# Hybrid decoder step: value pages of the decode batches issued from GpSimd's queue instead of SyncE's

### What does this kernel compute?

```python
k_split = ka_all.reshape(b, s_len, H_A, 2, DH_A)
s1 = jnp.einsum('bqhd,bshd->bhqs', a1, k1) * scale      # a1, k1: first halves of the heads
s2 = jnp.einsum('bqhd,bshd->bhqs', a2, k2) * scale
pr = jax.nn.softmax(s1, axis=-1) - lam * jax.nn.softmax(s2, axis=-1)
out = jnp.einsum('bhqs,bshd->bqhd', pr, v)              # v: 32 value pages and the new row
# group B only, for the selection of its positions:
rel = jax.nn.relu(jnp.einsum('bqhd,bsd->bqhs', qqi, ki))
```

### Which lines change?

The function `value_page` moves from SyncE's program to GpSimd's. Its wait for a free buffer, its load of the page number into a register and its DMA go along. On SyncE it stood in front of the index and key page of step p; on GpSimd it stands at the end of step u, behind the index product and the gate steps, by the same table `VLOAD` (step 0: page 0, ..., step 4: page 3, ..., step 7: pages 6 and 7, from step 12 on page u+1).

```diff
@@ SyncE
-                def value_page(b, v):
-                    vv = b * (NPG + 1) + v
-                    if vv >= 3:
-                        sp.wait_ge(v_free, vv - 2)
-                    if v < NPG:
-                        page = sp.value_load(ptab[0:1, b * NPG + v:b * NPG + v + 1], min_val=0, max_val=POOL - 1)
-                        sp.dma_start(ring_v[vv % 3], cv[ds(page, 1), :, :].rearrange("o p d -> (o p) d")).then_inc(v_rdy[vv % 3], 16)
-                    else:
-                        sp.dma_start(ring_v[vv % 3][0:1, :], zs_d[b:b + 1, VA:VA + 1024]).then_inc(v_rdy[vv % 3], 16)
...
                         for v in VLOAD[p]:
                             if v == 17:
                                 half(2 * c + 3)
-                            if it >= 1:
-                                value_page(it - 1, v)
@@ GpSimd
+                def value_page(b, v):
+                    vv = b * (NPG + 1) + v
+                    if vv >= 3:
+                        pool.wait_ge(v_free, vv - 2)
+                    if v < NPG:
+                        page = pool.value_load(ptab[0:1, b * NPG + v:b * NPG + v + 1], min_val=0, max_val=POOL - 1)
+                        pool.dma_start(ring_v[vv % 3], cv[ds(page, 1), :, :].rearrange("o p d -> (o p) d")).then_inc(v_rdy[vv % 3], 16)
+                    else:
+                        pool.dma_start(ring_v[vv % 3][0:1, :], zs_d[b:b + 1, VA:VA + 1024]).then_inc(v_rdy[vv % 3], 16)
...
                         if it >= 1 and u in (8, 10):
                             gate(it - 1, (u - 8) // 2)
+                        if it >= 1:
+                            for v in VLOAD[u]:
+                                value_page(it - 1, v)
```

### Where does the old version spend its time?

The page is one execution under the profiler, slowest core; times in us unless marked ns, Lnnn a source line. Parts: engine busy times, 40 slices in busy tenths (PEclk is TensorE's granted clock), DMA queues, the critical chain, the costliest instruction groups (busy, mean ns, idle before and its releaser), DMA issues. The chain is left out here.

```text
span 3884.0 us, 51115 instructions
## 1 busy us (share of the span) xinstructions
PE 3462.2 (89%) x19443; PEld 2731.1 (70%) x19473; DVE 1499.6 (39%) x2854; ACT 845.5 (22%) x1870; POOL 511.6 (13%) x464
## 2 busy tenths in 40 slices
PE   5979999999998988997186899899889999999999
PEld 3667677777776666775133777777768888788887
DVE  2037777777767777622562111111100002311111
ACT  4011344444421212121001122222210002200000
POOL 0002333333332323300003000000000000000000
PEclk9989999999999999998597899999999999999999
DMA  9775677776776756743002011110310111210102
GB/s 343 247 216 147 225 238 255 230 256 222 255 232 216 223 202 219 243 143 104 0 1 65 22 28 39 42 29 6 130 53 24 43 38 62 92 49 24 49 24 87
DMA packets 357958, 497.61 MB, mean 128 GB/s; under 512 B 59793, under 2 KB 280234, under 8 KB 356578
## 3 DMA queue, kind: packets, MB, share of 16 engines
q1 hardware_dynamic: 353440, 486.12, 39.1%
q0 software_dynamic: 1536, 4.20, 0.4%
q10 hardware_dynamic: 2770, 4.46, 0.3%
HBM read 466.81 MB, written 27.90 MB: 127 GB/s over the span
## 5 line engine op out<-in xcount | busy, mean ns | idle before, releaser
L1155 PE MATMUL Z<-W,hT 128*128 128x256 f32 x4608 | 1073.7, 389 | 3.0 <-PEq L116 3.0
L1155 PEld LDWEIGHTS Z<-W,hT 128*128 128x128 f32 x4608 | 869.3, 193 | 210.5 <-issue 97.7
L2079 PE MATMUL Z<-W,hT 128*128 128x256 f32 x2048 | 455.7, 381 | 4.3 <-PE DB L2090 2.3
L2012 PE MATMUL Z<-W,hT 128*128 128x256 f32 x2048 | 446.5, 380 | 1.3 <-ACT small L2141 1.3
L2079 PEld LDWEIGHTS Z<-W,hT 128*128 128x128 f32 x2048 | 390.2, 191 | 61.0 <-issue 7.8
L2012 PEld LDWEIGHTS Z<-W,hT 128*128 128x128 f32 x2048 | 389.2, 191 | 57.2 <-issue 4.6
L781 POOL TENSOR_TENSOR big<-big,qib 128x256 f32<-128x256 f32 x256 | 232.8, 927 | 874.6 <-DMA big<-in_cache_idx_k_dram 718.6
L928 DVE TENSOR_REDUCE page_sc<-big 128x16 f32<-128x1024 f32 x256 | 309.5, 1209 | 1.2 <-POOL big L785 0.6
L917 DVE TENSOR_TENSOR big<-big,qb 128x1024 f32<-128x1024 f32 x192 | 258.5, 1347 | 63.7 <-DMA qb<-zs_d 45.9
L1715 PE MATMUL Z<-W,hT 128*128 128x256 f32 x896 | 210.1, 395 | 0.0
L1715 PE MATMUL DB<-W,hT 128*128 128x256 f32 x896 | 198.8, 380 | 0.0
(11 more groups left out here) (483 smaller groups left out, 3457.0 us busy)
## 6 DMA issues: line engine op xcount, KB each, us to landing
big<-in_cache_diff_k_dram SPq DMA_DIRECT2D x256, 512.0 KB, 4.5
big<-in_cache_diff_v_dram SPq DMA_DIRECT2D x256, 512.0 KB, 5.0
W<-in_w_in_dram SPq DMA_DIRECT2D x27, 2048.0 KB, 10.0
W<-in_w_in_dram SPq DMA_DIRECT2D x72, 512.0 KB, 7.1
W<-in_w_in_dram SPq DMA_DIRECT2D x16, 1024.0 KB, 7.2
W<-in_w_out_dram SPq DMA_DIRECT2D x8, 2048.0 KB, 12.3
W<-in_w_ple_gate_dram SPq DMA_DIRECT2D x8, 2048.0 KB, 8.2
big<-in_cache_idx_k_dram SPq DMA_DIRECT2D x256, 32.0 KB, 4.1
```

The lines of the kernel that those rows point to most:

```text
L1155: mm = pe.matmul(Z[b][:, 0:CW], hT[:, 8 * f + k, n * P:(n + 1) * P], Wr[:, q % 3, k, :], start=(f == 0 and k == 0), stop=(f == 1 and k == 7))
L2012: mm = pe.matmul(Z[t % 2][:, 0:CW], hT[:, k, t * P:(t + 1) * P], W[:, s, k, :], start=(k == 0), stop=(k == KT - 1))
L2079: pe.matmul(Z[b][:, 0:CW], hT[:, k, t * P:(t + 1) * P], W[:, 1 - s, k, :], start=(k == 0), stop=(k == KT - 1))
```

### What were the times without the change?

| | before |
|---|---|
| time, median of 3 | 3878.92 us |
| the profiled execution: its time, its span | 3885.66 us, 3884.0 us |
| PE busy | 3462.2 us (89%) |
| DVE busy | 1499.6 us (39%) |
| ACT busy | 845.5 us (22%) |
| POOL busy | 511.6 us (13%) |
| mean granted TensorE clock | 0.945 |
| value page, issue to landing, median of 256 | 5.0 us |
| index page, issue to landing, median of 256 | 4.1 us |

### Faster or slower?

The kernel now needs 20.6% more time.

The changed kernel takes 4680.55 us (median of 4 runs, 4677.0 to 4685.74); the kernel before, run beside it, 3881.77 us. The ratio is 1.2058, with a 95% interval of 1.2037 to 1.2079: 799 us slower.

What follows compares the result with a forecast made beforehand. TensorE was taken to set the pace in the decode batches, with value pages barely holding it up. 3879 us plus 808 for stalls, minus 60 for vanished waits, plus 75 for the clock gave about 4700 us, range 4450 to 4900.

Steps and rivals of the forecast that it cites:

- The place, not the amount, decides: GpSimd's index-product bursts: a tile's first value page hangs on that tile's own scores, leaving no slack; before, 9 us ahead.
- The dearest step, 49 stalls of 16.5 us, 808 us: TensorE waiting for the first value page in 7 tiles times 7 iterations: 49 x 16.5 = 808 us.
- Tile 0 escapes: First tile of an iteration: it wants its value pages late and probably has no stall; nothing was added for it.
- Existing waits that vanish, 60 us: Waits already in the kernel that vanish behind the new stall, giving back about 60 us.
- The clock, 75 us: TensorE's granted clock: idle gaps lower it, costing 1 to 2 us a tile, 75 us in all.
- The sum: Whole kernel: 3879 + 808 - 60 + 75, about 4700 us.
- The way to the other side: SyncE, freed of value waits, brings index pages early, GpSimd stays a tile ahead: near 3870 us; chance of faster 0.03.

### Why was the prediction right?

The kernel became 799 us slower, 3881.77 to 4680.55 us. The main cause, in one sentence: each tile's first value page was issued behind an index product that cannot start before that tile's own scores are done, so TensorE stood still 14.6 us in each of 49 tiles (717 of the 752.7 us that it waited for value pages). Forecast were 4700 us, between 4450 and 4900. Step by step:

**The place, not the amount, decides: right.** The forecast followed the chain scores, maxima, key sum, key page, index page, product, value page and found no slack. The trace after the change shows these steps one behind the other in 14.9 us, and three runs back them. With the pages issued by GpSimd four steps sooner the kernel took 3928.93 us. With them back on SyncE but held until the same products it took 4811.7 us. With the value pages left on GpSimd where the change put them and only the index pages moved forward it took 4313.53 us.

**The dearest step, 49 stalls of 16.5 us, 808 us: the count right, the size 13% too large.** 49 waits of over 12 us were measured, 14.6 us in the mean, 717 us. Each of the four pieces that the forecast added up for one tile was smaller in the mean of the 49: from the end of the scores to GpSimd's first product 8.6 us (forecast 9.4), that product 0.7 (1.0, a third of three), from its end to the start of the issue 0.9 (1.5 for register load and issue, a guess that no row priced), from the issue to TensorE's start 4.4 (5.0, the median landing before). That the landing was shorter because there was less other traffic (the share of busy DMA engines in the stage fell from 0.72 to 0.45) is not shown.

**Tile 0 escapes: nearly.** It was priced at nothing, and pays 35.5 us in the seven iterations, in 14 waits of up to 5.1 us.

**Existing waits that vanish, 60 us: right.** 59.5 us went: a matmul's wait for VectorE's combined exponents (38.6 us), and two for VectorE's scaling of the prompt attention's output (`kiT`, 12.2 and 8.7 us).

**The clock, 75 us: right in kind, too small.** TensorE's busy time grew by 101.7 us for the same instructions, as the granted clock of the stage fell from 0.98 to 0.79. In one wait of 15 us, in which TensorE stood still, the grant averaged 0.59, in the ten us behind it 0.78, and in the ten after that 1.00. The first two are means over two levels: late in the wait and in the first products behind it the grant was 0.50, which is 1.2 GHz, and 1.00 is 2.4 GHz. Eight value products took 1.03 in place of 0.61 us, the 32 products behind them 8.92 in place of 7.17 us: 2.2 us in this tile, and 101.7 us over 49 stalls is 2.1. The windows of that tile (start and end, length; busy us of TensorE, its weight loads, VectorE, ScalarE, GpSimd; clock, DMA share, GB/s):

```profile
1096.50:1111.78 15.28, 0.37 (x6) 0.11 (x2) 11.66 (x17) 4.07 (x12) 4.63 (x6) 0.59 0.51 146
1103.00:1105.00 2.00, 0.00 (x0) 0.00 (x0) 1.30 (x2) 0.00 (x0) 0.00 (x0) 0.50 0.90 317
1111.78:1122.00 10.22, 10.22 (x44) 7.84 (x44) 0.14 (x1) 0.00 (x0) 3.21 (x4) 0.78 0.44 145
1113.00:1115.00 2.00, 2.00 (x5) 1.59 (x6) 0.00 (x0) 0.00 (x0) 1.98 (x4) 0.50 0.51 115
1122.00:1132.23 10.23, 10.12 (x65) 7.24 (x64) 0.84 (x5) 4.65 (x9) 0.00 (x0) 1.00 0.75 218
```

The Trainium skill, "TensorE: Matmul & The Clock Gate", section "HAM oscillation — how this bites in real kernels", describes this pattern: a DMA wait inside each tile lets the clock fall, and each tile starts cold. The trace agrees, with 0.50 late in the wait and still 0.50 in the first products behind it.

**The sum: near, and in part by luck.** A stall cost 14.6 us of standing still and some 2.1 us of slower work. Against the profiled executions (791 us longer; the sum had 823) the stalls were set 91 us too high (808 for 717), tile 0 31 us too low (nothing, for 35.5 less the 4.2 us of waits before), the clock 27 us too low (75 for 101.7). The last two made up for 58 of the 91 us. The place of the loss and the count of stalls were reasoned; that the wrong sizes nearly cancel is luck.

**The way to the other side, that SyncE without value waits would keep GpSimd a tile ahead (3870 us): it didn't happen.** SyncE was still held by the key buffers, hence by VectorE's key sum: in the attention stage it waited for these sums 1301.7 us (442.6 before), and the last index page of the tile traced went out 5.5 us after that tile's scores ended.

### What carries over to other kernels?

A DMA issue that moves to another engine's program inherits everything that this program has waited for. Before moving it, follow the instruction it will stand behind back to its own sources; if the engine that needs the data is among them in the same tile, the whole chain becomes a stall, however cheap the issue (0.58 us here). And if such a move is wanted, put the issue far enough forward that nothing it stands behind belongs to the tile that wants the data: the same queue with the issues four steps sooner, a tile ahead, lost 1.2% in place of 20.6%. Make sure that the step it moves to is itself done early: behind the last product of the tile before, which often came late itself, the pages cost 3.2%.

### What did the hardware show?

Issued from GpSimd, a page of 512 KB landed 4.7 us (median; 3.5 to 8.5) after its issue, against 5.0 us (3.4 to 7.4; the 176 pages whose landing the trace has) from SyncE in the kernel before. The DMA engines were less busy in the first case (0.45 of the attention stage, 0.72 before). With the pages issued by GpSimd four steps sooner they were as busy as before (0.72 in both), and the median was again 4.7 us (3.5 to 9.2). An issue held GpSimd for 0.58 us and SyncE's queue for 0.33 us. So for transfers of this size GpSimd's queue showed no slower landing; what it costs is 0.25 us more of the issuing engine.

The Trainium skill, "DMA: Bandwidth & Descriptors", section "Anatomy of one DMA — SWDGE (gpsimd) path", gives for one transfer from GpSimd's queue 2.0 us plus the bytes at 436 GB/s, an estimate of 3.2 us for 512 KB. The shortest landing in the trace, 3.5 us, is near it; the median is above. Key pages and weights were in flight beside them, but no run shows that they make the difference.
